# A weight ring with places by unit size, and filler work taken up without pacing, in a hybrid attention and expert layer on eight cores

### What is the reference?

```python
mod = silu(c) @ w_ada + b_ada                       # 2048 -> 6 x 2048
sh1, sc1, gt1, sh2, sc2, gt2 = split(mod, 6)
h  = rms(x,  g_pre_mix) * (1 + sc1)  + sh1          # latents
hc = rms(xc, g_pre_mix) * (1 + scc1) + shc1         # context, from c_ctx
qa, ka, va, cq, ckv, kpe, ga, gb = split(h @ w_in)  # and the same of hc
oa = neighbourhood_attention(qa, ka, va, kac, vac, na_rpb)   # 16 heads x 64, window 8 x 16, bias, mask
q  = rms(cq, mla_g_q) @ mla_w_q_b                   # 8 heads, 128 + 64 rotated
kv = rms(ckv, mla_g_kv) @ mla_w_kv_b                # keys and values of 8 heads x 128
ob = latent_attention(q, kv, rope(kpe))
y  = (sigmoid(ga) * (oa @ w_branch_a) + sigmoid(gb) * (ob @ w_branch_b)) @ w_out
x  = x + gt1 * rms(y, g_post_mix)
h2 = rms(x, g_pre_ffn) * (1 + sc2) + sh2
# PEER: product-key search, 8 heads, the best 16 of 128 x 128 experts each
scores = (h2 @ peer_w_query) . peer_subkeys ;  idx, gate = top16, softmax
f  = sum(gate * gelu(h2 . peer_u[idx]) * peer_v[idx])
x  = x + gt2 * rms(f, g_post_ffn)
```

### What was edited?

The ring becomes one area of `RING` = 14336 words (56 KB a partition, 7 MiB). A unit takes as much as it needs, right behind the one before, and wraps to the start where it would not fit. It may be loaded when all units that lie under its place are done; nine semaphores take turns, so at most nine units are under way. All units over 1 MiB are split: `ada1`, `qa`, `gate`, `wkn`, `wa`, `wb`, `wo`, `wq`, `gt2` into halves of 1 MiB, `cq` and `qb` into 0.75 MiB, `wv` into four of 0.5 MiB, each asked for where it is used. TensorE's matmuls are the same, except that the sixth `ckv` unit now follows the last modulation columns.

```diff
-W_SLOTS = 3
-SLOT = 4096
+RING = 14336
+W_SEMS = 9
+def ring_places():
+    at, places, free_after = 0, [], []
+    for n, (name, _) in enumerate(UNITS):
+        size = SIZE[name]
+        if at + size > RING:
+            at = 0
+        under = [m for m in range(n) if places[m] < at + size and at < places[m] + SIZE[UNITS[m][0]]]
+        free_after.append(max(under + [n - W_SEMS]) + 1)
+        places.append(at)
+        at += size
+    return places, free_after
...
-ADA2_BY_GROUP = (0, 2, 3, 4)
-ADA2_EARLY = sum(ADA2_BY_GROUP)
-ADA2_KPE = 8
-ADA2_FROM = 8
+ADA2_BY_GROUP = (0, 3, 4, 4)
+ADA2_CKV = 6
+ADA2_KPE = 2
+ADA2_KPT = 5
+ADA2_CQ = 20
+ADA2_AFTER = {0: ("ada1", 7)}
...
-                if n >= W_SLOTS:
-                    sp.wait_ge(unit_done, n - W_SLOTS + 1)
...
-                if (name, i) == ("wa", 1):
-                    sp.wait_ge(ml_s, MPAIRS)
+                if FREE_AFTER[n] > 0:
+                    sp.wait_ge(unit_done, FREE_AFTER[n])
+                sp.dma_start(M.w[:, PLACE[n]:PLACE[n] + SIZE[name]], a[name][i]).then_inc(w_ld[n % W_SEMS], 16)
+                if (name, i) == ("wa", 0):
+                    sp.wait_ge(na_pv, PAIRS)
...
-            pool.wait_ge(unit_done, done("kpe", 0))
-            pool.memset(M.qz[:, :, :, :], 0.0).then_inc(qz_zero, 1)
...
+            act.wait_ge(unit_done, done("kpe", 0))
+            act.dma_start(M.bias[:, :, :], a["bias"]).then_inc(na_ld, 16)
+            act.dma_start(M.mask[:, :], a["mask"]).then_inc(na_ld, 16)
             k_copy(0)
...
+            act.wait_ge(cq_t, 1)
+            for c in range(6):
+                last = act.activation(M.cqT[:, c, :], ps[...], ACT.Copy, scale=M.vecs[:, VEC_GQ + c:VEC_GQ + c + 1])
```

More of the change, by code:

```diff
@@ new lines @@
+NA_GATES = dict(zip((0, 2, 3, 4, 5, 6, 7, 8), range(8, 24, 2)))
+UNITS += [("gate", i) for i in range(8, 24)] + [("wkn", 0), ("wkn", 1)]
+ML_UNITS = [("gate", 24), ("gate", 26), ("gate", 28), ("gate", 30), ("wa", 0), ("wa", 2)]
+for s in range(7):
+    if s < len(ML_UNITS):
+        name, i = ML_UNITS[s]
+        UNITS += [(name, i), (name, i + 1)]
+    if s >= 3:
+        UNITS += [("wv", s - 3)]
+UNITS += [("wb", i) for i in range(4)] + [("wa", i) for i in range(4, 8)] + [("wb", i) for i in range(4, 8)]
@@ new lines @@
+UNITS += [("wo", i) for i in range(16)] + [("wq", i) for i in range(16)] + [("gt2", i) for i in range(GT2_UNITS)]
+AT = {u: n for n, u in enumerate(UNITS)}
+SIZE = {"ada1": 2048, "ckv": 1024, "kpe": 1024, "ka": 2048, "va": 2048, "qa": 2048, "cq": 1536, "gate": 2048,
+        "qb": 1536, "wkn": 2048, "wv": 1024, "wa": 2048, "wb": 2048, "wo": 2048, "wq": 2048, "gt2": 2048}
+def ring_places():
[9 more added lines that the diff above has]
+    return places, free_after
@@ L175, in build @@
     sem = nc.alloc_semaphore
[L177 removed]
+    w_ld = [sem(f"w_loaded{i}") for i in range(W_SEMS)]
     unit_done = sem("unit_done")
@@ L512, in ada2, with ada2s @@
                                          ALU.mult, ALU.add).then_inc(a_used, 1)
+            taken = [0]
+            def ada2s(n):
+                for _ in range(n):
+                    ada2(taken[0])
+                    taken[0] += 1
             def x_normed(k0, k1):
@@ L527, in _ @@
                     x_normed(12, KD)
-                for u in range(taken, taken + ADA2_BY_GROUP[g - 1] if g else 0):
-                    ada2(u)
-                    taken += 1
+                ada2s(ADA2_BY_GROUP[g])
                 dve.wait_ge(xn_ok, min(4 * g + 4, KD))
@@ L572, in _ @@
             dve.tensor_copy(M.kpe[half(1), 0:TC - NKV], ps[half(1), 6, 0:TC - NKV]).then_inc(kpe_ok, 1)
-            for u in range(ADA2_EARLY, ADA2_EARLY + ADA2_KPE):
-                ada2(u)
+            dve.memset(M.qz[:, :, :, :], 0.0).then_inc(qz_zero, 1)
+            ada2s(ADA2_KPT)
             dve.wait_ge(kpe_ok, 1)
@@ L581, in _ @@
             dve.tensor_tensor(M.kpT[:, :], M.kpT[:, :], M.kpe_s[:, :], ALU.add).then_inc(kpT_ok, 1)
-            for u in range(ADA2_EARLY + ADA2_KPE, ADA2):
-                ada2(u)
+            dve.wait_ge(na_ld, 32)
+            dve.tensor_tensor(M.bias[:, :, :], M.bias[:, :, :], M.mask[:, :].unsqueeze(1).to_broadcast([P, PAIRS, BAND]),
+                              ALU.add).then_inc(bm_ok, 1)
+            ada2s(ADA2_CQ)
+            dve.wait_ge(root_ok, 1)
+            dve.reciprocal(M.rs[:, 0:1], M.root[:, 0:1]).then_inc(rs_ok, 1)
+            ada2s(ADA2 - taken[0])
             dve.wait_ge(a_used, ADA2)
@@ L885, in _ @@
             pe.wait_ge(csilu_ok, 2)
-            for i in range(4):
+            for i in range(8):
                 ada1_unit(i)
@@ L994, in _ @@
             square_sum(0, 5)
-            gate_unit(0)
-            gate_unit(1)
+            for i in range(4):
+                gate_unit(i)
             v_unit(5)
@@ L1147, in _ @@
             transposed(M.y, 0, 5, y_t)
-            for i in range(2):
-                rows(BRANCH_BANKS[1][1], "wb", 2 + i, M.obT, 4 * i, i == 0, i == 1)
+            for i in range(4):
+                rows(BRANCH_BANKS[1][1], "wb", 4 + i, M.obT, 2 * i, i == 0, i == 3)
             pe.wait_ge(yT_ok, 1)
```

235 lines of the change are left out of this document (115 added, 120 removed).

### What does the profiler show before the change?

One profiled execution on the slowest core, in us unless ns is written; L12 is line 12 of the kernel. 1 busy time (PEld: TensorE's weight loads), 2 busy tenths in 40 slices (PEclk: granted clock), 3 DMA queues, 4 the chain that ended last, 5 costly groups with the idle time before them and its releaser, 6 DMA issues.

```text
span 1300.6 us, 9594 instructions; the slowest of 8 cores (1276.2 to 1300.6 us)
## 1 busy us (share of the span) xinstructions
PE 984.1 (76%) x4001; PEld 430.3 (33%) x4001; DVE 425.6 (33%) x707; ACT 106.5 (8%) x226; POOL 157.5 (12%) x192
## 2 busy tenths in 40 slices
PE   0676969999996079869988775877677777777775
PEld 0232323554332023325456221323333333333332
DVE  4601203542333430032222101265444433344433
ACT  4100103000000010112111001110000000000000
POOL 2000000000000100000000000005232232322210
PEclk9788879999998589979998987776989999988998
DMA  9978866789998658869675999797999999999996
GB/s 273 317 260 260 271 229 209 257 315 297 340 314 285 255 193 275 266 240 310 224 270 205 291 339 348 231 352 227 336 334 331 337 336 335 330 335 330 337 335 247
DMA packets 44572, 376.44 MB, mean 289 GB/s; under 512 B 5472, under 2 KB 6384, under 8 KB 9456
## 3 DMA queue, kind: packets, MB, share of 16 engines
q0 software_dynamic: 26528, 192.97, 44.0%
q1 hardware_dynamic: 16416, 181.17, 41.2%
q10 hardware_dynamic: 1584, 1.68, 0.5%
HBM read 375.27 MB, written 0.52 MB: 289 GB/s over the span
## 4 chain that ended last, share of the span: by engine, by line
DMA 56%; PE 35%; DVE 6%; issue 1%; ACT 1%; POOL 1%; SPq 0%; ACTq 0%; DVEq 0%
DMA u<-peer_u,idx 25%; DMA a_raw<-ada 11%; PE ps L828 8%; PE ps L870 7%; PE ps L952 4%; DMA w<-wo 3%; DMA w<-ada 3%; DMA v<-peer_v,idx 3%; PE ps L910 3%; DVE acc L511 3%; DMA w<-wq 2%; PE ps L841 2%; DMA x_rest<-x_restT 2%; PE ps L1073 2%; DMA mask<-mask 2%; DVE u L786 1%
## 5 line engine op out<-in xcount | busy, mean ns | idle before, releaser
L786 DVE SCALAR_TENSOR_TENSOR u<-u,ps 128x1024 f32<-128x1024 f32 x128 | 151.4, 1219 | 231.0 <-DMA u<-peer_u,idx 229.4
L1216 PE MATMUL ps<-h_hi,ident_r 128*128 128x512 f32 x256 | 124.6, 487 | 104.1 <-DVE u L786 103.4
L511 DVE SCALAR_TENSOR_TENSOR acc<-a_raw,c,acc 128x2048 f32<-128x2048 f32 x48 | 112.9, 2351 | 183.5 <-DMA a_raw<-ada 182.9
L1226 PE MATMUL ps<-v,wz 128*64 128x512 f32 x512 | 134.4, 650 | 4.3 <-DMA v<-peer_v,idx 4.1
L952 PE MATMUL ps<-w,x_kv 128*128 128x512 f32 x192 | 92.4, 618 | 53.6 <-ACT val_end L357 53.2
L1216 PEld LDWEIGHTS ps<-h_hi,ident_r 128*128 128x128 f32 x256 | 53.3, 208 | 187.6 <-DVE u L786 178.9
L1217 PE MATMUL ps<-h_lo,ident_r 128*128 128x512 f32 x256 | 112.2, 438 | 0.0
L910 PE MATMUL ps<-x_kv,w 128*128 128x448 f32 x256 | 97.6, 541 | 0.9 <-DMA w<-ka 0.9
L275 POOL DMA_INDIRECT u<-peer_u,idx x64 | 60.2, 941 | 287.5 <-DVE idx L754 190.7
L828 PE MATMUL ps<-w,h_own 128*64 128x512 f32 (+1 forms) x384 | 84.6, 583 | 0.0
L275 POOL DMA_INDIRECT v<-peer_v,idx x64 | 60.1, 939 | 157.4 <-PE ps L1226 143.1
(11 more groups left out here) (243 smaller groups left out, 730.6 us busy)
## 6 DMA issues: line engine op xcount, KB each, us to landing
a_raw<-ada POOLq DMA_DIRECT2D x48, 1024.0 KB, 8.7
w<-ada SPq DMA_DIRECT2D x16, 2048.0 KB, 16.3
w<-gate SPq DMA_DIRECT2D x16, 2048.0 KB, 10.8
w<-wo SPq DMA_DIRECT2D x8, 2048.0 KB, 14.3
w<-wq SPq DMA_DIRECT2D x8, 2048.0 KB, 13.6
w<-ka SPq DMA_DIRECT2D x8, 1024.0 KB, 7.4
w<-qa SPq DMA_DIRECT2D x4, 2048.0 KB, 12.8
w<-va SPq DMA_DIRECT2D x8, 1024.0 KB, 12.0
```

Source lines behind the costliest of these rows:

```text
L511: dve.scalar_tensor_tensor(M.acc[:, s, :], M.a_raw[:, u % A_SLOTS, :], M.c1[:, k:k + 1], M.acc[:, s, :], ALU.mult, ALU.add).then_inc(a_use ...
L786: dve.scalar_tensor_tensor(rows, rows, 1.0, psf[:, 512 * b:512 * b + 1024], ALU.mult, ALU.mult, accum_out=M.dots[:, t, j:j + 1]).then_inc( ...
L1216: pe.matmul(out, pick, M.h2_hi[:, j, :], start=True, stop=False)
L1226: last = pe.matmul(ps[half(h), j, :], M.wz[:, t, :], v_slot[t % V_SLOTS][:, at:at + 512], start=(t == 0), stop=(t == OWN - 1))
```

### How fast was the old version?

| | before |
|---|---|
| median of 3 runs | 1299.65 us (1297.15 to 1303.34) |
| profiled execution | 1302.42 us |
| its span on the slowest core (core 2) | 1300.6 us |
| spans of all cores | 1276.2 to 1300.6 us |
| TensorE busy | 984.1 us (76%) |
| VectorE, ScalarE, GpSimd busy | 425.6, 106.5, 157.5 us |
| HBM read | 375.27 MB, 289 GB/s over the span |
| chain that ended last, by engine | DMA 56%, TensorE 35%, VectorE 6% |

### Did it help?

New time over old: 0.928, so faster.

The changed kernel took 1202.2 us (median of 4 runs, 1196.95 to 1207.65) against 1298.4 us of the kernel before beside it: a ratio of 0.928, 95% interval 0.918 to 0.937. Timed again later it had 0.929 (0.920 to 0.938). 1212 us were forecast. Executions in which one die ran slower than the other are left out of every ratio; a median of all runs may hold them.

What follows compares the result with a forecast made beforehand. DMA and TensorE were taken to limit the first 884 us in turns, with time lost where neither works; DMA then streams the gathers. Terms -5 - 53.2 - 14.4 - 10.6 - 10 + 5 = -88.2 gave 1212 us, range 1186 to 1252.

Steps and rivals of the forecast that it cites:

- The clearing: Clearing qz on VectorE instead of GpSimd removes TensorE's whole wait on the value copy: -53.2 us.
- Is the norm in time?: Query norm's reciprocal behind 20 ada2 chunks, done at 393 us, before TensorE wants the normed query at about 441: nothing charged.
- Bias and mask: Loaded after kpe into own memory and summed before the 20 chunks, so TensorE's wait for the mask goes: -14.4 us.
- First stage: Modulation and latent projection: deeper ring and earlier filler, DMA the limit, columns at about 179.5 us; -5, bounds 0 and -14.
- wv and the late inputs: Earlier request for wv, in quarters, removes its 7.9 us wait and slow matmuls: -10.6 us, bounds -8 and -14.
- Branches to gather: Branches, output, queries, gate: a full ring ahead keeps DMA going, 158 us against 168; -10, bounds -3 and -20.
- Given back: Bytes moved during the old stall must move elsewhere; +5 us for late weights and the six copies, bounds 0 and +43.5.
- handed on to DMA: Rival: TensorE stops waiting for qz and waits for weights instead, 1230 to 1252 us; chance 0.24.
- the rival with 0.04: Norm waits behind the 20 chunks, making the kernel slower: 1317 us at 14 us a chunk; chance 0.04.
- Ring and filler do not do what they say: Rival: units land no earlier since DMA is full, only the two long waits go, 1238 to 1242 us; chance 0.06.
- The favourable bounds: The favourable ends of the terms' bounds, added together, said to give about 1193 us.
- A rule against it: Skill page's size rule would charge halved units 2 us a pair, 130 us; prediction held that halving costs nothing.

Runs made afterwards that it cites:

- b_qz: Kernel before with only the clearing of qz moved from GpSimd to VectorE, after the kpe copies; 1298.94 us, ratio 1.001.
- a_qzpool: Changed kernel with the clearing of qz put back on GpSimd, behind its issue of the 46th ada2 chunk; 1197.59 us, ratio 0.929.
- b_late: Kernel before with qz cleared on VectorE, query norm among the filler, early bias and mask, earlier late inputs; old ring and filler pacing; 1278.74 us, 0.982.
- b_fp: Kernel before with the edits to clearing, norm, bias, late inputs and filler, and a 48 KB ring placed by size with whole units; 1232.47 us, 0.956.
- a_ring48: Changed kernel with a 6 MiB ring, its last MiB unused; 1231.4 us, 0.956; timed again (a_ring48b) beside the changed kernel: 1204.64 us, 0.934.
- a_paced: Changed kernel with the filler pacing of the kernel before, ring and halves as changed; 1218.41 us, ratio 0.944.
- b_norm: Kernel before with qz cleared on VectorE, the norm's reciprocal after chunk 44 and query scaling on ScalarE; 1278.33 us, ratio 0.986.

### Why was the prediction right in sum and wrong in its terms?

The sum was -88.2 us on the span, -94.9 was measured (1300.6 to 1205.7), and 1202 us lies well in the range of 1186 to 1252. By stages the forecast holds too, but for the first stage and the 4.5 us of the gathers. By the edits to which I had booked the stages it fails in its largest terms.

- **The clearing, -53.2: the stage right, the edit wrong.** From `va` to the scores the span lost 53.9 us (198.3 to 144.4) with the +5 of the give-back due against it. But the clearing alone gave nothing (b_qz), and undoing it costs nothing (a_qzpool). The step that failed is "the whole 53.2 us of TensorE's wait go, if nothing else is late there. What would be late next is the query norm": the condition was named, and then met by counting 20 chunks instead of 31, as if the edit to the filler were a part of the clearing. Three things stood behind the same 48 chunks, the memset, `rs` and the rotation. By medians of the stage, in the old ring: 197.8 us before, 191.0 with the clearing (a difference within the spread of the cores), 184.8 with the norm (b_late), 146.5 with the earlier filler, which brings 38. The 143.8 of the changed kernel are no work of the ring: b_fp, with whole units, has 143.8 on visit D as well, and a_ring48 has 146.5 on visit C and 143.8 on D. But the shares depend on the order. With the filler left as in b_late, the new ring with half units brings the stage from 184.8 (visit B) to 158.6 (a_paced, visit C), and the filler then only 12 to 15 more. Of several causes with one source a trace shows only the one that comes last.
- **Is the norm in time? Yes, with other numbers.** 20 chunks were to begin at 265 and end at 393; the key rotation came at 276, and the last ended at 411.0, 6.7 us for each where 6.4 were expected; `rs` came at 429.12 when the root came, and it was wanted by 449.15. The predicted 441 to the transposes was 8 us early.
- **Bias and mask, -14.4.** The stage lost 16.9 us (70.0 to 53.1). In the chain of experiments it was again another edit: in b_norm the stage is at 54.4 already, because the query was late. In the changed kernel the query is not late, and whether the mask would be late there with its old load was not tried; so the term may still be due to its own edit.
- **First stage, -5: the mechanism right, the size off.** DMA share 1.00 from 55 to 171 and the modulation columns at 171.2 instead of the 179.5 forecast (59.5 and 119.2 make 178.7), since the first stretch was over at 55.1 instead of 59.5 and the 37.5 MiB then came at 338 GB/s instead of 330 (37.5 x 3.10 = 116 us). Yet the keys start at 229.4, only 0.8 us earlier. What failed here is the price of the three `ckv` units behind it, 33.3 us by the earlier trace rows. On core 3 they take 41.7, 13.9 us each and not 11.1, and the granted clock is 0.79 where it was 1.00:

```profile
172.91 41.69 PE ps L898 x84
```

The `kpe` work behind them takes 14.9 us (214.6 to 229.5) where it took 12.2. On cores 0, 1, 4 and 5, whose clock is higher, the keys start at 219.3 to 225.4, median 221.2, against 227.2 on the same cores before: there the term is -6.
- **wv and the late inputs, -10.6.** 101.7 to 90.6, -11.1. The later wait alone gives 2.7 (b_late); the rest comes with the half units and quarters (90.6 in a_ring48b against 96.6 in b_fp).
- **Branches to gather, -10.** 168.1 to 154.8, -13.3 on the slowest cores; by medians 163.8 to 153.9, of which the last MiB makes 5.3, half units 2.1 and the rest is in every kernel of visits B to D, also where nothing was changed here.
- **Gathers, 0.** -4.5 on the slowest core. b_qz has 410.3 too, so this is no effect of the change.
- **Given back, +5.** The stage from `va` to the scores gave nothing back: TensorE had 2 us of idle time there. `ka` gave back 5.6 us, with TensorE busy throughout at a clock of 0.94. So the sum got its +5 from another source than the late weights that it was booked for, which is luck.
- **The rivals.** The stall was not handed on to DMA. It was handed on to the norm when the edit stood alone (b_qz), the mechanism of the rival with 0.04; in the changed kernel it does not happen, and not for its filler alone: with the filler of before in the changed ring (a_paced) the norm is in time too. "Ring and filler do not do what they say" is refuted by b_late to changed kernel, 0.982 to 0.929, more than twice the step of 22 thousandths that a_ring48 made between two visits. The favourable bounds, summed as they are stated, give a span of 1185 us and not the 1193 of the prediction; no conclusion here hangs on it.
- **A rule against it.** 1 MiB units run at 338 GB/s for a full share (55 to 171 us) and 2 MiB units did 335: halving cost nothing. The Trainium skill, "DMA: Bandwidth & Descriptors", section "Measured (HBM→SBUF, 128 partitions, SWDGE, issued from GpSimd)", says that its figures are of one core with the other core of its pair idle, and that with both cores of an HBM domain streaming each gets roughly 358 GB/s. The trace, with 340 at most in the stretches above, agrees with that.

### What carries over to other kernels?

A wait in the list says who came last, not what to repair: follow the releaser back to what it stood behind, and list everything else that stands behind the same thing. Here three signals stood behind one train of filler. Removing them one by one moved the stall from value copy to norm to rotation; in the old ring moving the train set TensorE free, and the new ring with the train in its old place left a wait of 10.6 us. Two edits that each do most of the work must be tried in both orders before either is given a price. And compare kernels of one visit only: the same kernel took 1231 and 1205 us on one chip at two times, as big a step as the largest that an edit brought within one visit (28 us, b_fp to a_ring48b). Dividing by the kernel before did not take it out, as the ratio moved as well, from 0.956 to 0.934.

### What did the hardware show that I had not expected?

**A clock that differs between cores and times while TensorE is busy.** In the changed kernel's profiled execution, core 4 (first row from 171 to 219.3, second to 334) against core 3 above:

```profile
171.00:219.30 48.30, 47.80 (x159) 18.32 (x151) 20.10 (x19) 10.89 (x26) 4.22 (x8) 0.96 0.93 320
219.30:334.00 114.70, 114.70 (x348) 55.44 (x347) 47.41 (x25) 7.73 (x12) 9.50 (x18) 1.00 0.89 300
```

The same key units take 114.7 us at 1.00 and 121.2 at 0.94, TensorE busy throughout in both. Cores 2, 3, 6 and 7 have 0.79 to 0.81 from 171 us to the keys, the others 0.89 to 0.96, and are 8 to 22 us slower at the end. In the repeat only cores 2 and 3 were so. The kernel before shows 1.00 there, on all eight cores. In visit C all eight cores of a_ring48 were lower in the key stage, in visit D none. First a_ring48 (core 3), then a_ring48b (core 1):

```profile
231.20:357.60 126.40, 126.40 (x347) 59.44 (x346) 49.86 (x26) 7.73 (x12) 9.51 (x18) 0.90 0.82 270
```

```profile
227.00:341.70 114.70, 114.70 (x347) 55.46 (x346) 44.96 (x24) 7.75 (x12) 8.45 (x17) 1.00 0.85 287
```

A busy TensorE that runs 10% slower is worth 12 us in this stage, more than the ring's last MiB. The Trainium skill, "TensorE: Matmul & The Clock Gate", section "Seeing it yourself", tells of a limiter that takes a whole die to 13/16, 0.81, once three of its cores run dense matmuls. The level agrees with the 0.79 to 0.81 of the four cores; that the whole die goes down does not, since cores 0, 1, 4 and 5 stayed above. What decides which cores are granted less, and when, these runs leave open.

**DMA has a hole in the key stage.** Its share from 229.5 to 350.7 is 0.79, less than the 0.91 before, though the ring is deeper. VectorE waits there for a product of TensorE before the key rotation, until 275.6, and no filler moves meanwhile:

```profile
L614 DVE TENSOR_TENSOR kpe_s<-ps,key_sin 128x448 f32<-128x448 f32 x1 | 0.6, 624 | 17.9 <-PE ps L961 17.9
```

The share by stretches:

```profile
250.00:260.00 10.00, 10.00 (x29) 5.25 (x28) 2.89 (x2) 0.64 (x2) 0.53 (x1) 0.81 0.62 214
260.00:270.00 10.00, 10.00 (x30) 5.21 (x28) 0.00 (x0) 1.60 (x2) 0.00 (x0) 0.90 0.51 210
270.00:290.00 20.00, 20.00 (x63) 10.76 (x62) 9.88 (x6) 2.78 (x4) 1.05 (x2) 1.00 0.48 159
```

The lowest shares fall into this wait and just behind it; that the share is down to 0.62 before it begins is not explained by it. The hole costs nothing while TensorE is the limit there.
